# Token lists by slot from products of marked blocks and rows, and half of the result clears moved into the attention stage

## Chip, cores and metric

The kernel runs on one core of one Trainium2 chip. The metric is the device time of one execution in microseconds (us); the figure for a version is the median of its runs. TensorE is called PE, VectorE DVE, ScalarE ACT, GpSimd POOL and SyncE SP, as in the profile. PEld is PE's weight load.

## What is computed

One encoder layer on 2048 tokens of width 1024: RMS norm, one input projection, a bidirectional gated DeltaNet group (4 heads) beside a bidirectional attention group (8 query heads, 2 key/value heads, width 64), the output projection, and then a mixture of experts. The last part is what matters here:

```python
gate = gp_top * pf_top / jnp.sum(pf_top, axis=-1, keepdims=True)
expert = g_sel * EXPERTS_PER_GROUP + e_loc          # top 1 group of 4, top 2 experts of its 8
...
n_blocks = -(-(n_assign + N_EXPERTS * (ROUTE_BLOCK - 1)) // ROUTE_BLOCK)      # 64 blocks of 128 slots
...
dest = pad_start[e_sorted] + (jnp.arange(n_assign) - count_start[e_sorted])
x_buf = jnp.zeros((n_blocks * ROUTE_BLOCK, D), h.dtype).at[dest].set(xf[tok_sorted])
...
y_buf = lax.map(one_block, (x_buf.reshape(n_blocks, ROUTE_BLOCK, D), block_expert)).reshape(-1, D)
y = y_buf[dest] * gate_sorted[:, None].astype(h.dtype)
out = jnp.zeros((T, D), h.dtype).at[tok_sorted].add(y)
```

Each token has two slots (2048 x 2 = 4096 of 8192), each expert a whole number of 128-slot blocks. A final RMS norm follows.

## The kernel before, in words

The kernel is a row of stages, and between two stages all engines meet: `Stage.__exit__` (L55, L56) clears the stage's semaphores and lets every engine wait for every other. Inside a stage each engine has a program of its own, and semaphores order them. In the order of time the stages are the token and feature projections, `gated_delta`, `attention`, `mix_out`, `route`, `experts` and `combine`.

**`attention`** first turns and splits the keys (a block of its own, in which POOL clears the array `probs_T`, L1272), and then runs over 16 tiles of 128 queries. SP loads `w_out` (4 MB) and then, for each tile, waits until the queries of an earlier tile were turned and issues the two loads of the following tile's queries (`load_queries`, L1247). Its queue has nothing else to do. PE, DVE and ACT do the scores, the exponentials and the weighted sums.

**`route`** works out, from the router's logits, each token's two slots. SP loads four constants, writes 32.5 KB of zeros to the DRAM array `scratch_slot_token` (L1863), and then loads the up and down weights of experts 0 and 1 (`load_second`). DVE has one long chain in which each instruction waits for the one before it. It comes to `dest` (L1939): 128 partitions x 32 columns, the slot of token `t*128+p` for its k-th expert. After that, the same chain goes on with the small table that steers the next stage (L1941 to L1971). PE's two products in this stage count the tokens of each expert (L1986, L1987). POOL waits for `dest` and then writes the token's number into its slot in DRAM by scattered transfers, one for each of the 32 columns, with two in flight:

```python
for t in range(TILES):
    for k in range(TOP_K):
        if n >= 2:
            pool.wait_ge(scattered[n % 2], 16 * (n // 2))
        pool.indirect_dma_start(dr["slot_token"], bass.IndirectOffsetOnAxis(ap=dest[:, k, t:t + 1], axis=0),
                                tokens[:, t:t + 1], None).then_inc(scattered[n % 2], 16)
```

The stage ends when the last of them has landed. A slot that no token has keeps the number 0.

**`experts`** runs over the blocks of slots that are in use; with this input there are 47 (0 to 46). For a block, POOL loads its 128 token numbers from `scratch_slot_token` into `row_tokens` (L2159), waits for them, and gathers the 128 rows of `scratch_h` (L2162). PE turns the rows (L2308), ACT and DVE split them and the weights each into two parts (L2178, L2257, L2184, L2261), and PE multiplies (L2320). ACT stores the block's result to `scratch_y`. POOL prepares block b as soon as PE has turned the rows of block b-2. SP first walks a loop over all 64 blocks and, for those not in use (17 here), writes 512 KB of zeros to `scratch_y` (L2133); then it loads the weights of the next experts, each once the slot that it goes into has been read (L2020).

**`combine`** gathers, for each token, its two rows of `scratch_y`, weighs them, adds the residual and norms.

Of the kernel before, what the change touches and what calls it, by code (L numbers as in the profile page):

```python
# [1215 lines left out]
def attention(nc, top, dr, w_out):  # L1216
# [13 lines left out]
    with ExitStack() as ctx:  # L1230
# [17 lines left out]

        with ExitStack() as pre:
# [9 lines left out]
            with nc.Block() as block:  # L1259
# [564 lines left out]
def route(nc, top, dr, logits, dest, gate, table, weights):  # L1824
# [5 lines left out]
    with ExitStack() as ctx:  # L1830
# [3 lines left out]
        iota, before, ones = sb("iota", [P, 64]), sb("before", [P, P]), sb("ones_f", [P, P])  # L1834
        tokens = sb("token_ids", [P, TILES], I32)
# [17 lines left out]
        consts_in, cleared, chain, act_done, counted = sem("f_consts"), sem("f_cleared"), sem("f_dve"), sem("f_act"), sem("f_counted")  # L1853
        marks = {n: sem(f"f_{n}") for n in ("group_diff", "fine_diff", "counts", "dest")}
        scattered = [sem(f"f_scattered{k}") for k in range(2)]

        with nc.Block() as block:
            @block.sync
            def _(sp):
# [3 lines left out]
                sp.dma_start(dr["slot_token"], dr["c_slot0"]).then_inc(cleared, 16)  # L1863
# [3 lines left out]
            def _(dve):  # L1867
# [71 lines left out]
                dve.tensor_copy(dest[:, :, :], col[:, 0:TOP_K, :]).then_inc(marks["dest"], 1)  # L1939
# [30 lines left out]
                link(ts(eb[:, 3:4], incl[0:1, N - 1:N], -16.0, 16.0 * N_BLOCKS, ALU.mult, ALU.add))  # L1970
                link(dve.tensor_copy(table[:, BT_STORES, 0:4], eb[:, 0:4]))  # L1971
# [16 lines left out]

            @block.gpsimd
            def _(pool):  # L1990
                pool.wait_ge(cleared, 16)
                pool.wait_ge(marks["dest"], 1)
                n = 0
                for t in range(TILES):
                    for k in range(TOP_K):
                        if n >= 2:
                            pool.wait_ge(scattered[n % 2], 16 * (n // 2))
# [562 lines left out]
```

## Time and profile before

| | |
|---|---|
| Median of 3 runs | 3520.91 us (3517.69 to 3531.01) |
| Profiled execution, its own time | 3520.54 us |
| Its span in the profile | 3519.0 us |
| TensorE's mean granted clock | 0.949 of full speed |

The profile is that of one execution. Its own time is 1.5 us more than its span, and 0.4 us under the median. An instruction's row gives its start, its duration and, in brackets, how long its engine had been idle before it and what ended that.

### The profile page before, as it was taken

The page shows a single profiled execution, that of the slowest core. Times are in us where ns is not written, and L with a number is a line of the kernel's source. Part 1 is how long each engine was busy: PE and PEld are TensorE (multiplying, and loading weights), DVE is VectorE, ACT ScalarE, POOL GpSimd, SP SyncE. Part 2 cuts the span into 40 slices and gives each one's busy share as a digit, 9 for nine tenths or more (in the row PEclk, how much of TensorE's full clock was granted, in tenths as well). Part 3 has the DMA queues.
Part 4 walks back from the last instruction along what each step waited for, and adds up shares of the span by engine and source line. Part 5 has one row for each costly group of instructions (what it writes and reads, how often), then busy time and mean ns, then how long its engine had stood idle before and what let it go on. Part 6 is the DMA issues. An engine that isn't in the chain of part 4 may idle for free. (4 is left out here: it accounts for less than half of the span.)

```text
span 3519.0 us, 59019 instructions
## 1 busy us (share of the span) xinstructions
PE 3110.7 (88%) x19008; PEld 2653.5 (75%) x19008; DVE 2470.9 (70%) x3725; ACT 1961.0 (56%) x3437; POOL 546.9 (16%) x597
## 2 busy tenths in 40 slices
PE   7996999499999996999999999699359999999990
PEld 5774877389899985888888888588348888888870
DVE  4555655555555545888888888555459999999986
ACT  4443553234433444777777777322148888888872
POOL 0110000065555540000000000000221011111103
PEclk9998999699999998999999999899679999999995
DMA  4324122312112214000000000454357799977957
GB/s 145 113 91 146 50 83 78 98 41 79 60 60 67 82 37 109 16 18 12 15 18 12 15 12 7 139 182 179 136 166 273 252 335 396 365 277 272 378 185 304
DMA packets 283685, 466.71 MB, mean 133 GB/s; under 512 B 65445, under 2 KB 138149, under 8 KB 282554
## 3 DMA queue, kind: packets, MB, share of 16 engines
q1 hardware_dynamic: 256074, 375.76, 31.1%
q0 software_dynamic: 20736, 65.07, 5.2%
q10 hardware_dynamic: 6768, 24.64, 1.7%
q8 instruction: 44, 0.72, 0.1%
q14 instruction: 63, 0.52, 0.0%
HBM read 358.45 MB, written 107.00 MB: 132 GB/s over the span
## 5 line engine op out<-in xcount | busy, mean ns | idle before, releaser
L1462 DVE TENSOR_REDUCE row_max<-scores 128x1 f32<-128x512 f32 x512 | 351.3, 686 | 54.9 <-PE scores L1372 53.1
L1539 ACT ACTIVATE probs_T<-probs_turned 128x512 fp32r<-128x512 f32 x512 | 294.9, 612 | 163.6 <-PE probs_turned L1386 163.6
L1372 PE MATMUL scores<-kT,qT_tile 128*128 128x512 f32 x1024 | 358.1, 432 | 29.2 <-ACT probs L1531 27.8
L1473 DVE TENSOR_TENSOR probs_T<-probs_turned,probs_T 128x512 fp32r<-128x512 f32 x512 | 341.9, 684 | 34.8 <-ACT probs_T L1539 27.8
L1397 PE MATMUL pv<-probs_T,v_parts 128*128 128x256 f32 x2080 | 352.3, 292 | 0.0
L1531 ACT ACTIVATE probs<-scores,minus_max 128x512 f32<-128x512 f32 x512 | 344.2, 692 | 5.8 <-DVE minus_max L1468 5.8
L1386 PE MATMUL probs_turned<-ident_d,probs 128*128 128x128 f32 x2048 | 316.2, 277 | 7.0 <-DVE probs_T L1473 1.4
L1397 PEld LDWEIGHTS pv<-probs_T,v_parts 128*128 128x128 f32 x2080 | 293.6, 189 | 29.6 <-ACT o_by_channel L1548 10.6
L1386 PEld LDWEIGHTS probs_turned<-ident_d,probs 128*128 128x128 f32 x2048 | 239.1, 140 | 74.0 <-DVE probs_T L1473 39.0
L2257 DVE TENSOR_TENSOR w_piece_rest<-w_up_slots,w_piece_first 128x2048 fp32r<-128x2048 f32 x94 | 215.5, 2293 | 51.8 <-ACT w_piece_first L2178 51.8
L2178 ACT ACTIVATE w_piece_first<-w_gate_slots 128x2048 fp32r x94 | 180.9, 1924 | 123.1 <-issue 70.9
L2257 DVE TENSOR_TENSOR w_piece_rest<-w_down_slots,w_piece_first 128x2048 fp32r<-128x2048 f32 x94 | 215.1, 2290 | 20.3 <-ACT w_piece_first L2178 18.8
L2257 DVE TENSOR_TENSOR w_piece_rest<-w_gate_slots,w_piece_first 128x2048 fp32r<-128x2048 f32 x94 | 215.5, 2293 | 17.2 <-ACT w_piece_first L2178 14.5
L1372 PEld LDWEIGHTS scores<-kT,qT_tile 128*128 128x128 f32 x1024 | 156.7, 191 | 54.2 <-ACT probs L1531 51.7
L2178 ACT ACTIVATE w_piece_first<-w_down_slots 128x2048 fp32r x92 | 176.6, 1921 | 35.4 <-PE up_psum L2320 34.9
L2178 ACT ACTIVATE w_piece_first<-w_up_slots 128x2048 fp32r x94 | 180.0, 1915 | 0.0
L490 PE MATMUL proj_b<-x_first,w_first 128*128 128x512 f32 x384 | 156.6, 408 | 16.7 <-DVE x_rest L615 16.7
L1048 DVE TENSOR_TENSOR T_f<-T_f,bank_fb 128x256 f32<-128x256 f32 x80 | 33.7, 421 | 180.6 <-PE bank_fb L1144 124.9
L2320 PE MATMUL gate_psum<-w_piece_first,rows_T_first 128*128 128x512 f32 x376 | 151.9, 404 | 2.7 <-DVE rows_T_rest L2261 2.7
L2320 PE MATMUL down<-w_piece_first,hidden_T_first 128*128 128x512 f32 x376 | 151.4, 403 | 2.7 <-ACT y_block L2199 2.7
L490 PE MATMUL proj_b<-x_first,w_rest 128*128 128x512 f32 x384 | 152.8, 398 | 0.0
L490 PE MATMUL proj_b<-x_rest,w_first 128*128 128x512 f32 x384 | 152.3, 397 | 0.0
(456 smaller groups left out, 7587.5 us busy)
## 6 DMA issues: line engine op xcount, KB each, us to landing
w_gate_slots<-in_w_gate SPq DMA_DIRECT2D x32, 2048.0 KB, 12.7
w_up_slots<-in_w_up SPq DMA_DIRECT2D x32, 2048.0 KB, 15.7
w_down_slots<-in_w_down SPq DMA_DIRECT2D x32, 2048.0 KB, 9.4
scratch_y<-y_block ACTq DMA_DIRECT2D x47, 512.0 KB, 6.3
scratch_y<-zeros_g SPq DMA_DIRECT2D x17, 512.0 KB, 6.5
x_in<-in_x SPq DMA_DIRECT2D x16, 512.0 KB, 4.0
scratch_xT<-xT_tile POOLq DMA_DIRECT2D x16, 512.0 KB, 4.5
scratch_feat<-features SPq DMA_DIRECT2D x8, 1024.0 KB, 4.1
```

Source lines behind the costliest of these rows:

```text
L490: ins = pe.matmul(out, w[:, b % 2, k, :], x[:, k, c * 512:(c + 1) * 512], start=k == 0 and x is x_first and w is w_first, stop=k == KD - 1 ...
L1048: dve.tensor_tensor(x, x, change, ALU.subtract).then_inc(t_ready[d].sem, 1)
L1372: ins = pe.matmul(sc[:, c, :], qT[:, j, h, :], kT[:, h // GROUP, part, c * 512:(c + 1) * 512], start=part == 0, stop=part == 1)
L1386: ins = pe.transpose(tr[:, c % TB, q, :], prob[:, h % 2, (4 * c + q) * P:(4 * c + q + 1) * P], ident[:, :])
L1397: ins = pe.matmul(po[:, 0:2 * P], v_parts[:, t, 2 * m // GROUP, :], pT[:, m % 2, part, t, :, :].rearrange("p a b -> p (a b)"), start=t == ...
L1462: own.mark(dve.tensor_reduce(peak[:, h % 2, c:c + 1], sc[:, c, :], AX.X, ALU.max))
L1473: dve.tensor_tensor(part_of(h, 1, c), tr[:, c % TB, :, :], part_of(h, 0, c).bitcast(F32), ALU.subtract).then_inc(parts_ready.sem, 1)
L1531: act.activation(prob[:, h % 2, c * 512:(c + 1) * 512], sc[:, c, :], ACT.Exp, bias=bias[:, h % 2, 1:2], scale=SCALE, accum_out=row_sum[:, ...
L1539: act.activation(part_of(h, 0, c), tr[:, c % TB, :, :], ACT.Copy).then_inc(first_ready.sem, 1)
L2178: act.activation(w_first[:, place(b, j, x), :], src, ACT.Copy).then_inc(w_rounded, 1)
L2257: dve.tensor_tensor(w_rest[:, at_place, :], src, w_first[:, at_place, :].bitcast(F32), ALU.subtract).then_inc(ready.sem, 1)
L2320: ins = pe.matmul(out, x, w[:, at_place, cols:cols + 512], start=start and n == 0, stop=stop and n == 2)
```

## The change

Token numbers stay on the chip. From `dest`, DVE takes the block (shift by 7 bits) and the row (lowest 7 bits) of each of the 32 columns. For each column it marks the block among 64 and multiplies the mark by the token's number, and it marks the row among 128. PE then multiplies, for each column, the marked rows (128 x 128, the stationary side) with the marked blocks (128 x 64) and sums all 32 products in `slot_tokens_sum`. The result has a row of the block on each partition and a block in each column, and DVE copies it as integers to `slot_tokens`. POOL's scattered transfers and the clearing of `scratch_slot_token` go. In `experts` POOL copies one column of `slot_tokens` to `row_tokens` in place of the load from DRAM.

The clears of `scratch_y` move as well. SP, in `attention`, writes 1 MB of zeros with each tile: blocks 32 to 63 in all, whether in use or not. The loop over the 64 blocks goes from `experts`, with the table entry that counted its stores and the final wait for them. The zeros have 1024 columns now and not 256, and POOL sets them ahead of `probs_T`.

```diff
 attention:
+        zeros, zeros_set, zeroed = sb("zeros_d", [P, D_MODEL]), sem("d_zeros"), sem("d_zeroed")
...
                 def _(pool):
+                    pool.memset(zeros[:, :], 0.0).then_inc(zeros_set, 1)
                     pool.memset(pT[:, 1].bitcast(F32), 0.0)
...
                         load_queries(sp, *following(i, j))
+                    sp.dma_start(dr["y"].rearrange("(t a p) w -> t p a w", p=P, a=2)[bass.ds(i * 2 + (j + N_BLOCKS // 4), 1)].rearrange("o p a w -> (o p) a w"),
+                                 zeros[:, :].unsqueeze(1).broadcast_to([P, 2, D_MODEL])).then_inc(zeroed, 16)
...
                 sp.dma_start(w_out[:, :, :], dr["w_out"].rearrange("(k p) n -> p k n", p=P)).then_inc(w_out_in, 16)
+                sp.wait_ge(zeros_set, 1)
                 rounds(sp, None, tile)
                 sp.wait_ge(w_out_in, 16)
+                sp.wait_ge(zeroed, 16 * (N_BLOCKS // 4))
 route:
-        iota, before, ones = sb("iota", [P, 64]), sb("before", [P, P]), sb("ones_f", [P, P])
-        tokens = sb("token_ids", [P, TILES], I32)
+        iota, before, ones = sb("iota", [P, P]), sb("before", [P, P]), sb("ones_f", [P, P])
+        tokens = sb("token_ids", [P, TILES])
...
-                sp.dma_start(dr["slot_token"], dr["c_slot0"]).then_inc(cleared, 16)
                 weights.load_second(sp)
...
-                dve.tensor_copy(dest[:, :, :], col[:, 0:TOP_K, :]).then_inc(marks["dest"], 1)
+                link(dve.tensor_copy(dest[:, :, :], col[:, 0:TOP_K, :]))
+                flat = lambda x: x.rearrange("p k t -> p (k t)")
+                link(ts(slot_int[:, 0, :], flat(dest[:, :, :]), 7, None, ALU.logical_shift_right))
+                own.mark(ts(slot_int[:, 1, :], flat(dest[:, :, :]), P - 1, None, ALU.bitwise_and))
+                own.wait()
+                link(dve.tensor_copy(slot_part[:, :, :], slot_int[:, :, :]))
+                marked = in_block[:, :, :, :].rearrange("p k t b -> p (k t) b")
+                link(tt(marked, slot_part[:, 0, :].unsqueeze(2).broadcast_to([P, ROWS, N_BLOCKS]),
+                        iota[:, 0:N_BLOCKS].unsqueeze(1).broadcast_to([P, ROWS, N_BLOCKS]), ALU.is_equal))
+                for k in range(TOP_K):
+                    own.mark(tt(in_block[:, k, :, :], in_block[:, k, :, :], along(tokens[:, :], N_BLOCKS), ALU.mult))
+                own.wait()
+                for k in range(TOP_K):
+                    half = slice(k * TILES, (k + 1) * TILES)
+                    tt(in_row[:, half, :], slot_part[:, 1, half].unsqueeze(2).broadcast_to([P, TILES, P]),
+                       iota[:, :].unsqueeze(1).broadcast_to([P, TILES, P]), ALU.is_equal).then_inc(marks["rows"], 1)
...
-                link(ts(eb[:, 3:4], incl[0:1, N - 1:N], -16.0, 16.0 * N_BLOCKS, ALU.mult, ALU.add))
-                link(dve.tensor_copy(table[:, BT_STORES, 0:4], eb[:, 0:4]))
+                link(dve.tensor_copy(table[:, BT_STORES, 0:3], eb[:, 0:3]))
+                dve.wait_ge(placed, 1)
+                link(dve.tensor_copy(slot_tokens[:, :], by_slot[:, :]))
...
+                for k in range(TOP_K):
+                    pe.wait_ge(marks["rows"], k + 1)
+                    for t in range(TILES):
+                        n = k * TILES + t
+                        ins = pe.matmul(by_slot[:, :], in_row[:, n, :], in_block[:, k, t, :], start=n == 0, stop=n == ROWS - 1)
+                ins.then_inc(placed, 1)
-            @block.gpsimd
...
 experts:
-                last = last_block(sp)
-                sp.wait_ge(zeros_set, 1)
-                with sp.Fori(0, N_BLOCKS) as b:
-                    with sp.If(b >= last + 1):
-                        sp.dma_start(tile_rows(dr["y"], b).rearrange("p (a w) -> p a w", w=ZW),
-                                     zeros[:, :].unsqueeze(1).broadcast_to([P, D_MODEL // ZW, ZW])).then_inc(zeroed, 16)
...
-                all_zeroed = sp.value_load(table[0:1, BT_STORES, 3:4], min_val=0, max_val=16 * N_BLOCKS)
-                sp.sem_inc(sp_settled, 1)
-                sp.wait_ge(zeroed, all_zeroed)
...
-                    pool.dma_start(ids[:, j, :], tile_rows(dr["slot_token"], b)).then_inc(ids_in[j], 16)
-                    pool.wait_ge(ids_in[j], k)
+                    pool.tensor_copy(ids[:, j, :], slot_tokens[:, at_block(b)]).then_inc(ids_ready.sem, 1)
+                    pool.wait_ge(*ids_ready.now(b))
...
-                dve.memset(zeros[:, :], 0.0).then_inc(zeros_set, 1)
```

## Rows read from the trace of the kernel before

**Rows 1.** Windows of attention's tiles, `route` and `experts`; columns as in the first line.

```profile
core 0: us, PE busy (x) PEld busy (x) DVE busy (x) ACT busy (x) POOL busy (x), PEclk, DMA share, GB/s
1376.00:2226.00 850.00, 816.62 (x5519) 696.50 (x5517) 739.67 (x1500) 650.63 (x1624) 8.14 (x15) 1.00 0.06 14
2498.80:2576.50 77.70, 3.78 (x4) 1.17 (x4) 29.68 (x98) 2.06 (x4) 32.21 (x32) 0.52 0.31 111
2576.50:3443.60 867.10, 839.60 (x3956) 696.55 (x3956) 752.00 (x424) 669.76 (x471) 96.72 (x96) 0.98 0.81 295
```

**Rows 2.** Timeline of `route` from `dest` to its end: start, duration, engine, line.

```profile
2526.45 0.18 DVE L1939 CAST dest<-columns_f 128x32 int32<-128x32 f32 x1
2526.54 2.27 DVE L1941 TENSOR_TENSOR block_compare<-blocks_upto,iota 1x2048 f32<-1x2048 f32 x1
2527.51 2.22 POOL L1998 DMA_INDIRECT scratch_slot_token<-token_ids,dest  x1 [298.86 <-DVE dest L1939]
...
2536.87 0.16 DVE L1971 CAST block_table<-block_expert 1x4 int32<-1x4 f32 x1
...
2570.28 0.97 POOL L1998 DMA_INDIRECT scratch_slot_token<-token_ids,dest  x1 [1.21 <-DMA scratch_slot_token<-token_ids,dest]
2576.45 0.34 SPq L2128 DMA_DIRECT2D ident_g<-c_ident  x1
```

**Rows 3.** Groups by line in `route`: POOL's scatter, and a small integer operation.

```profile
L1998 POOL DMA_INDIRECT scratch_slot_token<-token_ids,dest x32 | 32.2, 1007 | 310.4 <-DVE dest L1939 298.9 <-issue 6.4 <-DMA scratch_slot_token<-token_ids,dest 5.1
...
L1928 DVE TENSOR_SCALAR expert_blocks_int<-expert_blocks_int 128x32 int32<-128x32 int32 x1 | 0.2, 182 | 0.0
```

**Rows 4.** Groups by line in `experts`: a DVE operation over 1024 columns.

```profile
L2261 DVE TENSOR_TENSOR rows_T_rest<-rows_turned,rows_T_first 128x1024 fp32r<-128x1024 f32 x47 | 57.3, 1219 | 4.8 <-ACT rows_T_first L2184 4.8
```

**Rows 5.** Timeline: a 64-column product at full clock; the last router products, at half.

```profile
2226.33 0.66 PE L1406 MATMUL pv_folded<-two_identities,o_by_channel 128*128 128x64 f32 x4 [0.47 <-ACT o_by_channel L1548]
...
2493.96 3.63 PE L1803 MATMUL router<-w_router,h_T 128*128 128x36 f32 x16 [1.11 <-ACT h_T L1685]
```

**Rows 6.** Windows of one us, in which the granted clock has just risen.

```profile
2517.00:2518.00 1.00, 0.00 (x0) 0.00 (x0) 0.86 (x5) 0.00 (x0) 0.00 (x0) 0.94 1.04 383
...
2592.00:2593.00 1.00, 1.00 (x5) 0.83 (x4) 1.00 (x1) 0.47 (x1) 0.66 (x1) 0.89 0.00 0
```

**Rows 7.** Timeline from the end of `mix_out` to the start of `route`.

```profile
2497.62 0.20 ACT L1690 ACTIVATE logits<-router 128x36 f32<-128x36 f32 x1 [3.72 <-PE router L1803]
2498.82 0.35 SPq L1861 DMA_DIRECT2D iota<-c_iota  x1
```

**Rows 8.** Timeline of the start of `experts`.

```profile
2576.97 0.59 POOL L2159 DMA_DIRECT2D row_tokens<-scratch_slot_token  x1 [5.72 <-POOLq L56]
2580.18 0.99 POOL L2162 DMA_INDIRECT rows<-scratch_h,row_tokens  x1 [2.62 <-DMA row_tokens<-scratch_slot_token]
2584.57 1.94 PE L2308 MATMUL rows_turned<-ident_g,rows 128*128 128x128 f32 x8 [67.77 <-DMA rows<-scratch_h,row_tokens]
...
2601.09 0.50 PE L2320 MATMUL up_psum<-w_piece_first,rows_T_first 128*128 128x512 f32 x1 [1.29 <-DVE w_piece_rest L2257]
2601.76 23.91 SPq L2133 DMA_DIRECT2D scratch_y<-zeros_g  x17
2609.43 0.66 PE L2315 MATMUL hidden_turned<-ident_g,hidden 128*128 128x128 f32 x4 [1.97 <-DVE hidden L2266]
```

**Rows 9.** Waits in `experts`: POOL for PE, in us, times, longest.

```profile
POOL row_tokens L2159 <- PE rows_turned L2308: 516.4, 46, 15.2
```

**Rows 10.** A window at the middle of `experts`.

```profile
2900.00:3000.00 100.00, 100.00 (x476) 83.23 (x475) 90.81 (x52) 80.41 (x56) 13.74 (x12) 1.00 1.04 397
```

**Rows 11.** DMA issues: KB of each, median us from issue to landing.

```profile
scratch_feat<-features SPq DMA_DIRECT2D x8, 1024.0 KB, 4.1
```

**Rows 12.** Timeline of attention's first block.

```profile
1336.69 6.92 POOL L1272 MEMSET probs_T<- 128x8192 f32 x1 [41.40 <-POOLq L56]
1352.77 1.91 ACT L1286 ACTIVATE v_parts<-v_in 128x2048 fp32r<-128x2048 f32 x1 [19.50 <-DMA v_in<-scratch_v]
```

More of the change, by code:

```diff
@@ L1821, with route @@
 W_DMAS = 16
-def route(nc, top, dr, logits, dest, gate, table, weights):
+def route(nc, top, dr, logits, dest, gate, table, slot_tokens, weights):
     G, E, N = N_GROUPS, PER_GROUP, N_EXPERTS
@@ L1852, in route @@
         rank, tot = ps("rank_in_tile", [P, TILES, N]), ps("tile_totals", [P, TILES, N])
-        consts_in, cleared, chain, act_done, counted = sem("f_consts"), sem("f_cleared"), sem("f_dve"), sem("f_act"), sem("f_counted")
-        marks = {n: sem(f"f_{n}") for n in ("group_diff", "fine_diff", "counts", "dest")}
-        scattered = [sem(f"f_scattered{k}") for k in range(2)]
+        by_slot = ps("slot_tokens_sum", [P, N_BLOCKS])
+        consts_in, chain, act_done, counted = sem("f_consts"), sem("f_dve"), sem("f_act"), sem("f_counted")
+        marks = {n: sem(f"f_{n}") for n in ("group_diff", "fine_diff", "counts", "rows")}
+        placed = sem("f_placed")
         with nc.Block() as block:
@@ L1987, in _ @@
                 pe.matmul(tot[:, :, :].rearrange("p t e -> p (t e)"), ones[:, :], rows, start=True, stop=True).then_inc(counted, 1)
-            @block.gpsimd
[L1990 to L1997, printed above, removed]
-                        pool.indirect_dma_start(dr["slot_token"], bass.IndirectOffsetOnAxis(ap=dest[:, k, t:t + 1], axis=0),
-                                                tokens[:, t:t + 1], None).then_inc(scattered[n % 2], 16)
-                        n += 1
-                for x in range(2):
-                    pool.wait_ge(scattered[x], 16 * (n // 2))
+                for k in range(TOP_K):
[4 more added lines that the diff above has]
+                ins.then_inc(placed, 1)
 class ExpertWeights:
@@ L2045, in load_second, with experts @@
                 self.load(sp, which, e, e)
-def experts(nc, top, dr, table, weights):
+def experts(nc, top, dr, table, slot_tokens, weights):
     PIECE = KD * FF // 2
@@ L2164, in _ @@
                 for b in range(2):
-                    gather(b, b, 16)
-                block_loop(pool, last_block(pool), lambda b, j: gather(b + 1, 1 - j, of_parity(b + 1, 1 - j)))
+                    gather(b, b)
+                block_loop(pool, last_block(pool), lambda b, j: gather(b + 1, 1 - j))
             @block.scalar
@@ L2492, in build @@
                     with Stage(nc) as stage:
-                        route(nc, stage, dr, logits, dest, gate, table, weights)
+                        route(nc, stage, dr, logits, dest, gate, table, slot_tokens, weights)
                 if until > 6:
                     with Stage(nc) as stage:
-                        experts(nc, stage, dr, table, weights)
+                        experts(nc, stage, dr, table, slot_tokens, weights)
                 if until > 7:
@@ L2523, in constants @@
     out["c_level"] = np.array(level, f).transpose(2, 1, 0, 3).copy()
-    out["c_iota"] = np.broadcast_to(np.arange(64, dtype=f), (P, 64)).copy()
-    out["c_slot0"] = np.zeros((SLOTS + P, 1), np.int32)
-    out["c_tokens"] = (np.arange(TILES)[None, :] * P + p[:, None]).astype(np.int32)
+    out["c_iota"] = np.broadcast_to(np.arange(P, dtype=f), (P, P)).copy()
+    out["c_tokens"] = (np.arange(TILES)[None, :] * P + p[:, None]).astype(f)
     return out
```

13 lines of the change are left out of this document (7 added, 6 removed).

## The prediction

> **What bounds the kernel now.** I read the stages first, in windows cut at their ends [rows 1]. In attention's 16 tiles PE is busy for 816.6 of 850 us; in `experts` for 839.6 of 867.1 us. Those stages are PE's. `route` is another matter: it takes 77.7 us, in which PE works for 3.8, DVE for 29.7 and POOL for 32.2, and the DMA engines are used to 0.31. It is a chain of short steps, and its time is that of whichever step is last.
>
> Next the timeline shows which step that is [rows 2]. `dest` is done at 2526.63. DVE then makes the table and is done at 2537.03. POOL's first scattered transfer starts at 2527.51, the last at 2570.28, and `experts` begins with SP's load at 2576.45. So for 39 us only POOL works. The group of POOL's line [rows 3] says what at: 32 transfers of 1.007 us, with 11.5 us of idle time between them (6.4 of issue, 5.1 of waiting for landings). What counts in this change is therefore what replaces the stretch from 2526.63 to 2576.45, which is 49.8 us.
>
> **The change part by part.**
>
> *The scatter goes.* Without it nothing holds `route` but DVE, PE and what the barrier costs.
>
> *DVE's new work, ahead of the table.* Shift and mask are 128x32 integer operations; the row of one has 0.182 us [rows 3], 0.21 with its link. The conversion of 64 columns I take at 0.25. That is 0.7 us. Marking the blocks is one operation with 32 x 64 = 2048 outputs per partition. L1941 is of the same form, both inputs broadcast: 2.27 us, 2.3 with its link [rows 2]. Two multiplications over 1024 columns: 2 x 1.22 [rows 4], 2.45. Two row marks over 2048 columns: 2 x 2.27 = 4.5. In all 10.0 us, so the table starts at 2536.6 in place of 2526.54. The table took 10.5 us and loses one step on a single element, which I take at 0.17, just under the 0.18 of the small operation: it ends at 2546.9. The last copy, 128x64 out of PSUM, I take at 0.3 with its link: 2547.2, if PE is done.
>
> *PE's new work, beside the table.* Each float32 product shows in this trace as two passes, so 32 products are 64 passes. They may start when the first row marks are there: 2526.63 + 0.7 + 2.3 + 2.45 + 2.27 = 2534.4, and the second half is never short of input, since its marks come 2.3 us later. Nearest price: four passes of 64 columns at the full clock take 0.66 us, start to end [rows 5], which is 0.13 to 0.165 each. At half clock, 16 router passes of 36 columns took 3.63 us, 0.23 each [rows 5]; I take 0.26, twice the 0.13. PE will have been idle for 17 us, since before 2517 [rows 6], and starts at half clock. From a cold start in `experts` (PE from 2584.57 [rows 8]) the granted clock rose at about 2592.1 [rows 6], after 7.5 us; after the counting products it had risen by 2517 [rows 6]. With 7.5 us at 0.26, 29 passes are done, and the other 35 take 4.6 us: PE ends at 2546.5. At half clock throughout it is 16.6 us, to 2551.0. So PE and DVE finish within a us of each other, and I let DVE's copy end at 2547.2. Bounds: 2547 (the table alone) to 2551.3.
>
> *The barrier.* From the end of ACT's last instruction in `mix_out` to SP's first in `route` are 1.0 us [rows 7]. At the end of `route` 5.2 us lie between the end of POOL's last issue and SP's first instruction [rows 2], but they hold the landing of that transfer. I take 1.0; 5.2 is the upper bound, and nothing was seen below 1.0. `experts` then begins at 2548.2 and not at 2576.45: **28.2 us less**.
>
> *Token numbers for the first block.* POOL's load of the first 128 numbers is issued at 2576.97 and the gather of the rows at 2580.18, 3.2 us later; PE waits for these rows until 2584.57 [rows 8]. The trace has no small POOL operation. From above, a clear of 8192 columns took 6.92 us [rows 12], and 3.2 us is what the load cost; from below, zero. The copy has one column, so I take 0.7 us with its wait: **2.5 us less** (0 to 3.2). ACT's and DVE's first weight splits are done before PE's rows and don't hold this back. For every other block POOL works ahead: it waited 516.4 us in 46 waits for PE [rows 9], and the saving is hidden there, so nothing.
>
> *The clears leave `experts`.* They took SP from 2601.8 to 2625.7 [rows 8], and no engine waits for them; the next weights can be loaded earlier than before, and a stage in which PE is busy for 100.00 of 100 us [rows 10] isn't short of weights. Zero, covered by PE's work. If the bubbles of PE in the first blocks, 1.29 us before 2601.09 and 1.97 us before 2609.43 [rows 8], were due to this traffic, up to 3.3 us would come on top.
>
> *The clears enter `attention`.* 16 stores of 1 MB, one per 53 us tile. The DMA share there is 0.06 [rows 1], and such a store lands in 4.1 us [rows 11]. On SP's queue each stands behind the loads of its own tile's queries and ahead of the next tile's, which are issued 53 us later. `w_out` and the loads for tiles 1 and 2 go out at the start, with two stores among them; tile 2's are needed two tiles later. The last store is issued with tile 15's queries, far ahead of the stage's end, so SP's new wait releases at once. POOL's extra clear of 1024 columns is an eighth of 6.92, 0.9 us: it then ends at 1344.5, and the other engines start only at 1352.77, when `v_in` has landed [rows 12]. Zero for all of this.
>
> **Sum:** 28.2 + 2.5 = 30.7 us. 3520.54 - 30.7 = 3489.8; the profiled execution lies 0.4 us under the median of 3520.91, so I forecast a median of **3490 us**, 0.9% less. A measurement of this kernel can tell about 0.5%, 17.6 us, from no change.
>
> **Rivals.**
>
> 1. *PE or the barrier takes the place of the scatter.* The clock stays at half for all 64 passes (2551.3 and not 2547.2: 4 us), and the barrier costs up to 4 us more. For it: PE is cold at the start, and the two ends are close. Against: [rows 6] show it rise in such stretches. 3490 + 4 = 3494; with both, 3498. Chance 0.17.
>
> 2. *More is gained.* The clears' traffic was behind PE's bubbles in the first blocks: another 3.3 us, 3486.5. For it: bubbles and clears stand close together. Against: each bubble there ends with DVE or ACT, not with a DMA. Chance 0.12.
>
> 3. *Slower: attention pays for the clears.* The place is each of 16 tiles; the mechanism is that the store of 1 MB holds a query load or takes SBUF or memory from the engines. If a tile were longer by the store's whole 4.1 us [rows 11], that is 16 x 4.1 = 66 us, and 3490 + 66 = 3556. From 0.8 us a tile the gain is under 0.5%, from 1.9 us it is gone, from 3.0 us a tile the kernel is slower by over 0.5%. Against: in `experts` PE is busy for 100.00 of 100 us while the DMA engines are used to 1.04 of their span at 397 GB/s [rows 10]. Chance 0.02; another 0.03 for 0.8 to 3 us a tile, which would be the band of no change (about 3505 at 1 us a tile).
>
> 4. *Slower: POOL's copy stops DVE.* DVE has 9.2 us idle in 100 [rows 10], 1.7 us in a block of 18.4. If each copy held DVE for more than that, DVE would be the bound; to be slower by over 0.5% it takes 1.7 + (30.7 + 17.6)/47 = 2.7 us per block. At the 3.2 us that the load took, 47 x (3.2 - 1.7) = 70 us are lost, 3560. Against: it is one column. Chance 0.01. The Trainium skill, page "SBUF — State Buffer", section "SBUF: two separate sides", has such a rule: VectorE and GpSimd share a port pair under an exclusive lock, and a VectorE operation with two SBUF inputs and a GpSimd operation that reads SBUF shut each other out for the whole instruction. By it DVE waits for as long as the copy takes, and the copy may wait for one of DVE's operations over 2048 columns. No row of before shows the pair, as POOL there only issues transfers.
>
> **How the numbers follow.** The forecast has 0.65, the rivals 0.17, 0.12, 0.05 and 0.01. The range goes from 3484 (rival 2 and a copy for nothing) to 3500 (rival 1 with both its parts, or one of them beside a first gather that gains nothing). Faster by over 0.5% is all but rivals 3 and 4: 0.94. Within 0.5%: 0.03. Slower: 0.03.
>
> **What would show it.** Right: `experts` begins 49 to 50 us after `route` begins, with DVE's copy out of PSUM as the last step, started at once or after under 1 us of waiting for PE; POOL's first gather 1 us after the stage's start; `experts` and `combine` of the old length, less 2.5 us; attention's tiles at 53 us. Wrong: DVE waits over 2 us for `slot_tokens_sum`; over 3 us from DVE's copy to SP's first load; DVE idle time with POOL's copy as its cause; or a longer attention stage, with query loads that end PE's waits.

## The result and the profile after

| | before | after |
|---|---|---|
| Median of 5 runs | 3528.65 us (3517.69 to 3531.01) | 3497.02 us (3490.92 to 3503.17) |
| Profiled execution, its own time | 3520.54 us | 3494.58 us |
| Its span | 3519.0 us | 3492.9 us |

The ratio is 0.9922, interval 0.9905 to 0.9938: 27.5 us less out of 3528.65, between 22 and 34. The forecast was 3489.8 / 3520.54 = 0.9913, inside that interval. The median after lies inside my range; counted from the comparison's own before, 3528.65 - 27.5 = 3501.1, it is 1 us past the upper end. The two profiled executions differ by 26.0 us, where the sum said 30.7.

The first view is again the stages, in windows cut at their ends (columns: stretch, its length, busy time of each engine, granted clock, DMA share, GB/s):

```profile
1376.00:2226.00 850.00, 816.37 (x5514) 696.45 (x5513) 740.70 (x1501) 652.31 (x1627) 8.18 (x15) 1.00 0.11 34
2500.50:2551.20 50.70, 17.58 (x68) 14.91 (x68) 38.83 (x106) 2.06 (x4) 0.00 (x0) 0.53 0.46 170
2551.20:3417.30 866.10, 841.86 (x3956) 698.33 (x3956) 751.96 (x423) 670.04 (x471) 157.83 (x96) 0.98 0.78 285
```

Against [rows 1], `route` went from 77.6 to 50.7 us. POOL's 32.2 us of work in it are gone, PE's went from 3.8 to 17.6. `attention` has the same busy times at a DMA share of 0.11 in place of 0.06, and `experts` is 1.1 us shorter. The timeline of the same stretch as [rows 2], in the kernel after (start, duration; in brackets the idle time before it and what ended that):

```profile
2528.07 0.18 DVE L1951 CAST dest<-columns_f 128x32 int32<-128x32 f32 x1
...
2528.94 2.29 DVE L1959 TENSOR_TENSOR block_marked<-slot_part,iota 128x2048 f32<-128x2048 f32 x1
2531.27 2.36 DVE L1962 TENSOR_TENSOR block_marked<-block_marked,token_ids 128x1024 f32<-128x1024 f32 x2
2533.66 4.49 DVE L1966 TENSOR_TENSOR row_marked<-slot_part,iota 128x2048 f32<-128x2048 f32 x2
2536.01 13.92 PE L2021 MATMUL slot_tokens_sum<-block_marked,row_marked 128*128 128x64 f32 x64 [17.59 <-DVE row_marked L1966]
...
2547.58 0.16 DVE L1998 CAST block_table<-block_expert 1x3 int32<-1x3 f32 x1
2550.04 0.23 DVE L2000 CAST slot_tokens<-slot_tokens_sum 128x64 int32<-128x64 f32 x1 [2.30 <-PE slot_tokens_sum L2021]
2551.21 0.34 SPq L2146 DMA_DIRECT2D ident_g<-c_ident  x1
```

DVE's new work takes 9.9 us, from 2528.25 to 2538.15, where 10.0 were priced. The table ends at 2547.74. Then DVE waits 2.30 us for PE, whose 64 passes took 13.92 us, 0.215 each. From the end of DVE's copy (2550.27) to SP's first instruction are 0.94 us. The windows at the beginning and end of PE's work show why it took that long:

```profile
2536.00:2538.00 2.00, 1.99 (x10) 1.99 (x10) 2.00 (x1) 0.00 (x0) 0.00 (x0) 0.50 0.00 0
...
2548.00:2550.00 2.00, 1.93 (x10) 1.74 (x9) 0.00 (x0) 0.00 (x0) 0.00 (x0) 0.50 0.00 0
```

The granted clock was 0.50 of full, the lower of its two levels (1.2 GHz), from first to last. I had let it rise after 7.5 us. The start of `experts`, same view as [rows 8]:

```profile
2551.24 0.18 POOL L2168 COPY row_tokens<-slot_tokens 128x1 int32<-128x1 int32 x1 [321.15 <-POOLq L56]
2552.34 1.03 POOL L2171 DMA_INDIRECT rows<-scratch_h,row_tokens  x1 [0.93 <-POOL row_tokens L2168]
2556.77 1.94 PE L2316 MATMUL rows_turned<-ident_g,rows 128*128 128x128 f32 x8 [6.84 <-DMA rows<-scratch_h,row_tokens]
...
2561.08 0.80 PE L2328 MATMUL gate_psum<-w_piece_first,rows_T_first 128*128 128x512 f32 x1 [2.37 <-DVE rows_T_rest L2270]
...
2574.03 0.50 PE L2328 MATMUL up_psum<-w_piece_first,rows_T_first 128*128 128x512 f32 x1 [1.27 <-DVE w_piece_rest L2266]
...
2582.36 0.66 PE L2323 MATMUL hidden_turned<-ident_g,hidden 128*128 128x128 f32 x4 [1.99 <-DVE hidden L2275]
```

PE has its first rows 5.56 us after the stage begins; before it was 8.12. That is the 2.56 us I had priced at 2.5, though not part by part: from the copy's start to the gather are 1.10 us, where the load took 3.21 and I had priced 0.7, and the other 0.5 us comes from POOL's first instruction, 0.03 us after the stage's start and not 0.52. The bubbles that rival 2 put down to the clears (1.29 and 1.97 us) are still there, 1.27 and 1.99 us, both ended by DVE, with no clear in this stage. In three windows of 2 us around the second bubble one sees what takes part of the gain away:

```profile
2581.20:2583.20 2.00, 0.84 (x6) 0.75 (x7) 2.00 (x3) 0.14 (x1) 0.00 (x0) 0.96 0.81 249
2583.20:2585.20 2.00, 2.00 (x6) 1.59 (x5) 1.91 (x2) 2.00 (x2) 0.00 (x0) 0.50 1.01 390
2585.20:2587.20 2.00, 2.00 (x7) 1.55 (x6) 1.61 (x1) 0.26 (x1) 0.00 (x0) 0.69 0.92 354
```

After the bubble PE goes on at half clock for 3.4 us, though it had reached the full one before. The kernel before had the same bubble without such a stretch behind it; the section on the start of `experts` comes back to this.

### The profile page after: what moved, and what is told of

It reads as the page before. It is cut to its first block and busy times, and to the rows that moved or that the text cites. A ratio compares the mean times of both kernels' runs of the same rounds, so it can differ in the third digit from the quotient of the medians.

```text
span 3492.9 us, 58805 instructions
## 1 busy us (share of the span) xinstructions
PE 3126.1 (89%) x19072; PEld 2668.7 (76%) x19072; DVE 2481.3 (71%) x3732; ACT 1962.3 (56%) x3437; POOL 576.1 (16%) x566
## 5 line engine op out<-in xcount | busy, mean ns | idle before, releaser
L1405 PEld LDWEIGHTS pv<-probs_T,v_parts 128*128 128x128 f32 x2080 | 293.5, 189 | 29.3 <-ACT o_by_channel L1556 10.5
L2266 DVE TENSOR_TENSOR w_piece_rest<-w_up_slots,w_piece_first 128x2048 fp32r<-128x2048 f32 x94 | 215.5, 2293 | 54.2 <-ACT w_piece_first L2187 54.2
L2266 DVE TENSOR_TENSOR w_piece_rest<-w_gate_slots,w_piece_first 128x2048 fp32r<-128x2048 f32 x94 | 215.6, 2293 | 17.0 <-ACT w_piece_first L2187 14.1
L2168 POOL COPY row_tokens<-slot_tokens 128x1 int32 (+1 forms) x48 | 50.5, 1052 | 929.8 <-PE rows_turned L2316 608.6
L1369 POOL DMA_DIRECT2D scratch_o_att<-o_tile x16 | 8.7, 545 | 875.9 <-DVE o_tile L1496 875.9
## 6 DMA issues: line engine op xcount, KB each, us to landing
w_gate_slots<-in_w_gate SPq DMA_DIRECT2D x32, 2048.0 KB, 13.1
w_up_slots<-in_w_up SPq DMA_DIRECT2D x32, 2048.0 KB, 15.3
```

The lines of the kernel that those rows point to most:

```text
L1405: ins = pe.matmul(po[:, 0:2 * P], v_parts[:, t, 2 * m // GROUP, :], pT[:, m % 2, part, t, :, :].rearrange("p a b -> p (a b)"), start=t == ...
L2168: pool.tensor_copy(ids[:, j, :], slot_tokens[:, at_block(b)]).then_inc(ids_ready.sem, 1)
L2266: dve.tensor_tensor(w_rest[:, at_place, :], src, w_first[:, at_place, :].bitcast(F32), ALU.subtract).then_inc(ready.sem, 1)
```

## The experiments

There are twelve runs: eleven kernels and, as e3, the kernel after once more. e5 to e11 have one execution each, so nothing is read from their totals. The totals of one kernel vary by 5 to 20 us, with up to 11 us of it in a stage that no version touches (last section), so I read stage lengths, from SP's first load in a stage to its first in the next, and use the totals as a check. All in us, worked out from each kernel's timeline; "clock" is the time from the start of `experts` to the rise of the granted clock to full, and "again" the time for which it fell back to half later in the first 60 us of the stage:

| kernel | attention | route | experts | clock | again | combine |
|---|---|---|---|---|---|---|
| before | 896.1 | 77.6 | 867.2 | 15.8 | 0 | 75.4 |
| after | 896.7 | 50.7 | 866.1 | 14.7 | 3.4 | 75.6 |
| e1 clears moved | 897.0 | 80.4 | 869.5 | 18.5 | 3.4 | 75.4 |
| e2 tokens on chip | 898.1 | 50.7 | 866.6 | 12.8 | 0 | 74.9 |
| e3 after, again | 897.0 | 50.8 | 864.0 | 13.1 | 0 | 75.3 |
| e4 best | 898.2 | 45.1 | 866.6 | 15.3 | 3.4 | 75.2 |
| e5 products twice | 897.1 | 64.3 | 866.0 | 14.7 | 3.4 | 75.5 |
| e6 PE warm | 898.0 | 50.0 | 865.2 | 13.6 | 3.4 | 75.7 |
| e7 clears of all | 897.7 | 50.8 | 866.9 | 15.9 | 3.4 | 75.9 |
| e8 POOL heavy | 898.2 | 50.6 | 900.9 | 21.5 | 3.4 | 75.5 |
| e9 half ahead | 896.4 | 48.8 | 866.5 | 15.1 | 3.4 | 76.1 |
| e10 one pass | 896.3 | 48.9 | 866.0 | 14.3 | 3.4 | 75.6 |
| e11 warm start | 897.2 | 50.7 | 863.0 | 8.1 | 0 | 75.8 |
| e12 best, warm | 897.4 | 44.9 | 864.3 | 6.2 | 3.4 | 75.7 |

### The two parts of the change alone

**e1** is the kernel before with only the clears moved, **e2** the kernel after with the clears back in `experts`; **e3** is the kernel after once more, with the same neighbours.

```diff
 e1, in before:
+ attention: the memset of zeros, one store of 1 MB per tile, the wait
- experts: with sp.Fori(0, N_BLOCKS) as b: with sp.If(b >= last + 1): ... zeroed
 e2, in after: the reverse
```

> Before, with the clears alone moved into attention; the scatter through DRAM stays. If the gain is route's alone, and the clears cost nothing in either place, the time is that of before within 3 us (ratio 0.999 to 1.001), attention stays at 896 to 897 us and experts at 867 us. If attention pays for the clears, it is longer by a us or more per tile (over 16 us). If the clears held back experts, experts is shorter than 867.2 us by up to 3.3 us (its first bubbles go).

> After, with the clears put back into experts. If the gain is route's alone: route 50 to 51 us and experts about 866 us as in after, ratio to before 0.992 to 0.993, equal to after within 0.1%. If moving the clears bought part of it: route still 51 us, but experts 867 us or more and 1 to 3 us less gain.

> The changed kernel once more, beside the two halves on the same chip: ratio 0.992 to 0.993. With the two halves' gains it says whether they add up; by my theory 0 + 27 = 27 us.

Measured on one chip, beside a before of 3526.27: e1 3526.29 us, ratio 1.0002 (0.9989 to 1.0015); e2 3496.43, 0.9921 (0.9907 to 0.9936); e3 3491.60, 0.9909 (0.9892 to 0.9926). So all that can be told from no change comes from the tokens. e3 is the kernel after once more: 34.7 us less here, 27.5 in the first comparison. What moving the clears is worth by itself can't be told from zero (e1's interval allows 4 us less to 5 more). Beside the tokens it may be worth a few us: e2's and e3's intervals overlap, but each of e2's five times (3495.07 to 3499.78) is longer than each of e3's four (3490.43 to 3494.99), and `experts` takes 866.6 us in e2 and 864.0 in e3, at nearly the same clock. In e2's profile PE had one bubble that after hasn't, while the DMA engines were full (the timeline's line, and the window around it). The third fence is the timeline of the kernel before at the same step, the second block's:

```profile
2601.78 0.66 PE L2329 MATMUL hidden_turned<-ident_g,hidden 128*128 128x128 f32 x4 [1.79 <-DVE hidden L2280]
```

```profile
2600.00:2605.00 5.00, 3.22 (x16) 2.75 (x17) 4.53 (x4) 2.91 (x3) 0.00 (x0) 1.00 1.07 391
```

```profile
2628.11 0.66 PE L2315 MATMUL hidden_turned<-ident_g,hidden 128*128 128x128 f32 x4 [0.76 <-DVE hidden L2266]
```

The two kernels with clears in `experts` have this bubble, 0.76 us long in before and 1.79 in e2; of the twelve without them only e8, with its POOL copies, has one there (0.45 us). So the clears are its likely cause; no run shows what they held up. For rival 2 as I had put it the answer is plain: without clears in `experts` the two bubbles that it named stayed in e1, 1.28 and 1.97 us. That e1's stage was 869.5 us, longer than before's 867.2, says nothing of the clears, since its clock rose 2.7 us later and fell back once. One miss in e1: its `route`, where no line was changed, took 80.4 and not 77.6 us. The scatter's waits for landings came to 9.1 us against 5.1 in [rows 3]; a chain of transfers has a spread of its own.

### What twice the clears cost attention

**e7** also clears blocks 0 to 31 there, two stores of 1 MB with each tile.

```diff
+ sp.dma_start(<rows i * 2 + j of the same view>, zeros...).then_inc(zeroed, 16)
-                sp.wait_ge(zeroed, 16 * (N_BLOCKS // 4))
+                sp.wait_ge(zeroed, 2 * 16 * (N_BLOCKS // 4))
```

> After, with a second store of 1 MB with each tile in attention (blocks 0 to 31 are cleared too, and written over later): 32 MB in place of 16 in the stage. If the clears are hidden there, attention stays at 896.5 to 898.5 us. If after's attention held a small price of the clears (0.5 us more than before in the two profiles, no more than the runs differ), twice the clears add as much again; a real price of 0.1 us per store would show as 1.6 us.

`attention` took 897.7 us. The stretch of [rows 1] in e1 and in e7:

```profile
1376.00:2226.00 850.00, 816.71 (x5513) 696.47 (x5512) 739.97 (x1500) 651.06 (x1625) 8.15 (x15) 1.00 0.11 34
```

```profile
1376.00:2226.00 850.00, 814.26 (x5452) 692.75 (x5452) 739.13 (x1492) 648.04 (x1619) 8.15 (x15) 0.99 0.17 59
```

Neither 16 nor 32 MB of clears show in it. The stage is 896.1 us without a clear and 896.3 to 898.2 in all eleven kernels with 16 MB of them (e2, without any, had 898.1), so rival 3 is refuted: with its 4.1 us a tile the stage would be 66 us longer, and with its least, 0.8 us a tile, 13 us. One store lands in 5.5 us in after, 7.1 in e7.

### What PE's passes cost in route

**e5** repeats all 32 products into the same sum, started anew. **e6** puts 16 products of 512 columns (32 passes; its expectation speaks of 13), whose results nobody reads, ahead of them. **e9** marks blocks and rows in halves, so that the first 32 passes can run while DVE marks the second half. **e10** is e9 with the marks in fp32r, for which a product is one pass: 32 in place of 64.

```diff
 e5, behind the loop of the products:
+                for n in range(ROWS):
+                    ins = pe.matmul(by_slot[:, :], in_row[:, n, :], in_block[:, n // TILES, n % TILES, :], start=n == 0, stop=n == ROWS - 1)
 e6, ahead of it:
+                for x in range(16):
+                    pe.matmul(spin[:, :], before[:, :], rows, start=True, stop=True)
 e9, DVE, in place of the whole marks:
+                for k in range(TOP_K):
+                    half = slice(k * TILES, (k + 1) * TILES)
+                    <blocks of this half; times token; rows of this half, marks["rows"] + 1>
 e10, e9 and:
+        in_block, in_row = sb("block_marked", ..., F32R), sb("row_marked", [P, ROWS, P], F32R)
```

> After, with all 32 products of the token numbers done a second time (the first sum is thrown away, the result is the same). If PE is last at the end of route, the stage grows by the whole price of 64 more passes: 13.7 us at the half clock's 0.215 us each, so route is 64.4 us. If the clock rises in the second 14 us, the passes after it take about 0.13 us or less and the stage grows by 8 to 12 us. If PE weren't the last (the table were), the growth would be less by the distance between the two ends, 2.3 us the other way: none here.

> After, with 13 products of 512 columns on PE between its counting products and the token numbers, into a bank of their own that nobody reads. If the half clock is what made PE last, the granted clock rises during them, the 64 passes take 7 to 8.5 us in place of 13.9, PE is done before the table, DVE's copy doesn't wait, and route is 48.3 to 48.6 us (50.7 in after). If the clock falls back or doesn't rise with these 64-column passes, route stays at 50.7.

> After, with DVE's marks made half by half (blocks, token numbers and rows of the first 16 columns, then of the second 16), everything still in float32. PE's first product starts 5.3 us after dest and not 7.8, the 64 passes keep their 0.215 us, and PE ends 2.3 to 2.5 us earlier, beside the table's end: route is 48.3 to 48.8 us (50.7 in after). If DVE, not PE, set the end, route is 50.7.

> The same, and marks and products in fp32r: 32 passes in place of 64. PE ends long before the table, so the stage stays at the table's end, 48.3 to 48.6 us, the same as with two passes. Less than that would mean that the table isn't the bound.

e5: `route` took 64.3 us, 13.6 more for 64 more passes. They lie fully on the path, and the granted clock was 0.50 over the second set too, as its window shows:

```profile
2546.00:2560.00 14.00, 14.00 (x68) 14.00 (x67) 0.00 (x0) 0.00 (x0) 0.00 (x0) 0.50 0.01 1
```

So PE worked for 27 us without a bubble and stayed at the lower level. The 7.5 us after which the clock rises in `experts` [rows 6] were no property of the time worked. In e6 the products of 512 columns did bring the clock up; then PE had to wait for the marks. Its timeline, and below it four windows of 2 us:

```profile
2527.29 14.69 PE L2019 MATMUL spin<-assigned_both,before 128*128 128x512 f32 x32
...
2545.10 13.19 PE L2024 MATMUL slot_tokens_sum<-block_marked,row_marked 128*128 128x64 f32 x64 [3.12 <-DVE row_marked L1967]
```

```profile
2529.00:2531.00 2.00, 2.00 (x6) 0.89 (x5) 1.68 (x9) 0.00 (x0) 0.00 (x0) 1.00 1.06 410
...
2543.00:2545.00 2.00, 0.00 (x0) 0.00 (x0) 2.00 (x2) 0.00 (x0) 0.00 (x0) 1.00 0.00 0
2545.00:2547.00 2.00, 1.90 (x13) 1.90 (x13) 2.00 (x2) 0.00 (x0) 0.00 (x0) 0.73 0.00 0
2547.00:2549.00 2.00, 2.00 (x11) 2.00 (x11) 2.00 (x2) 0.00 (x0) 0.00 (x0) 0.50 0.00 0
```

The full clock outlasted the 3.12 us of idling and was gone 0.9 us into the 64-column passes (0.73 in a window of 2 us): they took 13.19 us together, only 0.7 less than cold. `route` had 50.0 us, and the expectation that a warm PE would hide itself missed. Whether the idle stretch or the kind of passes lost the clock, e6 alone doesn't separate. The kernel before shows that idling is enough: PE's counting products end there at 2516.81, no pass follows, and the clock falls within this window:

```profile
2520.00:2522.00 2.00, 0.00 (x0) 0.00 (x0) 1.69 (x10) 0.00 (x0) 0.00 (x0) 0.64 1.04 415
```

That is 3.8 us after PE's last pass; in e6 it was 3.9. What e5 shows is that the 64-column passes don't win the clock back. Whether they would keep it if PE came to them without a pause, no run tests.

e9 and e10 take the wait away without the clock. In e9 the 64 passes still take 13.92 us, but PE starts 2.2 us earlier after the stage's start, and DVE's copy has no wait in front of it. The timeline of e9:

```profile
2530.43 13.92 PE L2019 MATMUL slot_tokens_sum<-block_marked,row_marked 128*128 128x64 f32 x64 [15.39 <-DVE row_marked L1964]
...
2544.72 0.23 DVE L1998 CAST slot_tokens<-slot_tokens_sum 128x64 int32<-128x64 f32 x1
2545.88 0.34 SPq L2144 DMA_DIRECT2D ident_g<-c_ident  x1
```

In e10 the second 16 passes and DVE's copy are:

```profile
2535.49 3.62 PE L2020 MATMUL slot_tokens_sum<-block_marked,row_marked 128*128 128x64 f32 x16 [1.10 <-DVE row_marked L1965]
...
2545.06 0.23 DVE L1999 CAST slot_tokens<-slot_tokens_sum 128x64 int32<-128x64 f32 x1
```

`route`: 48.8 us in e9, 48.9 in e10, 1.8 to 1.9 less than after. In e9 PE ends 0.4 us before the copy, in e10 6 us before it, and the stage is the same: it is DVE's bound. The sum had 49.4 for it, with a table 0.8 us later than it was.

### Does POOL's copy lock DVE out?

**e8** gives POOL three more copies per block, 1024 columns each, whose results nobody reads.

```diff
+                    for x in range(3):
+                        pool.tensor_copy(<pool_out, 128x1024>, <ident, repeated>).then_inc(spun.sem, 1)
+                        pool.wait_ge(*spun.now(b, x + 1))
...
+                pool.wait_ge(consts_in, 16)
```

> After, with three copies of 1024 float32 columns on POOL ahead of each block's copy of its token numbers, each waited for (they copy the identity to an array that nobody reads). If DVE and POOL shut each other out for whole instructions, DVE's operations with two inputs in SBUF start later or take longer, up to the copies' own length (3 us or more a block against DVE's 1.7 us of idle time), and experts is over 30 us longer than 866. If they don't, DVE's 2.29 us operations keep their length and experts stays within 3 us of 866, as POOL has over 10 us to wait in each block.

`experts` took 900.9 us, 34.8 more. POOL's and DVE's groups in e8 (busy, mean ns of one | idle before, releaser) and PE's wait for DVE there (us, times, longest), and then DVE's and POOL's groups in after:

```profile
L2172 POOL COPY pool_out<-ident_g 128x1024 f32<-128x1024 f32 x141 | 365.1, 2589 | 209.9 <-PE rows_turned L2324 194.4 <-POOL pool_out L2172 15.5
...
L2274 DVE TENSOR_TENSOR w_piece_rest<-w_gate_slots,w_piece_first 128x2048 fp32r<-128x2048 f32 x91 | 239.6, 2633 | 3.5 <-ACT w_piece_first L2195 0.7
...
PE hidden_turned L2331 <- DVE hidden L2283: 21.3, 45, 1.7
```

```profile
L2266 DVE TENSOR_TENSOR w_piece_rest<-w_gate_slots,w_piece_first 128x2048 fp32r<-128x2048 f32 x94 | 215.6, 2293 | 17.0 <-ACT w_piece_first L2187 14.1
...
L2171 POOL DMA_INDIRECT rows<-scratch_h,row_tokens x48 | 107.3, 2236 | 38.9 <-POOL row_tokens L2168 38.9
L2168 POOL COPY row_tokens<-slot_tokens 128x1 int32 x44 | 49.8, 1131 | 596.0 <-PE rows_turned L2316 596.0
L2168 POOL COPY row_tokens<-slot_tokens 128x1 int32<-128x1 int32 x4 | 0.8, 189 | 333.8 <-POOLq L56 321.2 <-PE rows_turned L2316 12.7
```

With the large copies DVE's split takes 2.63 us and not 2.29, its idle time before this split falls from 17.0 to 3.5 us, and PE waits for DVE 45 times, 21.3 us in all, where after has one such wait of 2.0. POOL still waits 194 us for PE and so is not the bound in the later blocks: rival 4's mechanism exists. It is not all of the 34.8 us, though. Six copies stand ahead of the first two gathers, three of them ahead of the first, and PE has its first rows 13.0 us after the stage's start and not 5.6; this is 7.4 us, and the clock rises 6.8 us later. The Trainium skill, page "SBUF — State Buffer", section "SBUF: two separate sides", has it that the engine which starts first holds the shared port pair for the whole instruction; e8 agrees, with both engines stretched (DVE's split from 2.29 to 2.63 us, POOL's copy from 1.03 us at the shortest to 2.59 in the mean). With the change's own copy of one column DVE's mean is 2293 ns, and 2293 it was in the kernel before. It is the POOL side that pays: 1.13 us for a copy that takes 0.19 at the start, and 2.24 us for an issue of the gather. Both lie in POOL's 600 us of slack. The 44 slow copies are also those whose column is picked by a register, so the lock's share in them stays open.

### The start of experts

**e11** lets PE, while it waits for the first rows, multiply weights that have landed (three products of 512 columns, one of 256) into a result that is overwritten later.

```diff
+                pe.wait_ge(weights.gate_in[0], 16)
+                fill(512)
+                fill(512)
+                fill(256)
                 turn_rows(0, 0, 16)
+                fill(512)
```

> After, with three wide products (512, 512, 256 columns of float32 from the first gate weights) on PE ahead of the first turned rows in experts, and one (512) between the turning and the first gate product; nobody reads them. In six profiles so far the clock rose 12.6 to 18.2 us after the stage's start, and the rows of the fourth block were split at 58.6 to 64.1 us, later where the rise was later. If the half clock of the first block is what varies there, it rises by 10 us after the stage's start now, the fourth block's rows are split at 55 to 58 us, and experts is 861 to 863.5 us (864.0 to 866.9 in after's kind). If not, experts stays at 864 to 867, or is longer by the up to 3 us that the wide products stand in the way of the rows.

The clock rose 8.1 us after the stage's start, while PE turned the first rows, and `experts` took 863.0 us, 3.1 less than in after and inside the 861 to 863.5 expected. The window of the rise, and the timeline, which shows a price as well: the fill ran past the landing of the rows, so that PE turned them 0.8 us later than in after.

```profile
2568.00:2570.00 2.00, 1.49 (x6) 0.66 (x4) 0.27 (x1) 1.33 (x2) 0.48 (x2) 0.88 0.01 2
```

```profile
2562.30 4.63 PE L2362 MATMUL down<-w_gate_slots 128*128 128x512 f32 x6 [3.20 <-DMA ident_g<-c_ident]
2566.73 1.90 PE L2316 MATMUL rows_turned<-ident_g,rows 128*128 128x128 f32 x8
```

The columns "clock" and "again" of the table are the other half of the answer. Without the fill, and e8 aside, the rise varies from 12.8 to 18.5 us among kernels with the same PE program in this stage. And after and nine others fell back to half clock for 3.4 us, starting 30 to 36 us into the stage, while before, e2, e3 and e11 did not. The bubbles are nearly the same in both groups, so they alone don't decide it; what does, no run shows. The window of e3 behind the bubble that has the fall in after, and that of e12:

```profile
2581.50:2583.50 2.00, 2.00 (x10) 1.67 (x9) 1.52 (x3) 1.65 (x2) 0.00 (x0) 1.00 1.03 383
```

```profile
2584.50:2586.50 2.00, 2.00 (x7) 1.56 (x6) 1.66 (x2) 2.00 (x2) 0.00 (x0) 0.52 1.01 388
```

If a us at half clock loses half a us of PE's work, which is an estimate, the fall costs 1.7 us. After and e3 are the same kernel, with 14.7 and 13.1 in "clock" and a fall in after alone: 1.7 + 0.8 = 2.5 us by the estimate, and the stages differ by 2.1 (866.1 and 864.0). So of e11's 3.1 us against after, part is the fall that it doesn't have. Against e3, which has none either, e11 gains 1.0 us; e12 against e4, both with a fall, 2.3.

### A version that beats both

**e4** is e10 with two more cuts. The expert of each block comes from a comparison down a column, turned by one small product, in place of a comparison over 2048 elements on one partition and its sum; and the first two gathers take their numbers straight from `slot_tokens`. **e12** adds e11's fill.

```diff
-                link(tt(cmp[:, :, :], ... ALU.is_le))
-                link(dve.tensor_reduce(eb[:, :], cmp[:, :, :], AX.X, ALU.add))
+                link(tt(upto[:, :], incl[:, :], tokens[:, 0:1].broadcast_to([P, N]), ALU.is_le))
+                dve.tensor_reduce(eb_col[:, :], upto[:, :], AX.X, ALU.add).then_inc(column, 1)
+                pe.matmul(eb_row[:, :], eb_col[:, :], ident[:, 0:N_BLOCKS], start=True, stop=True).then_inc(laid, 1)
...
+                    if early(b, 2):
+                        source = slot_tokens[:, b:b + 1]
```

> Four edits on after: marks are made half by half so that PE starts 2.4 us earlier; marks and products in fp32r, so that a product is one pass and not two (32 passes at the 0.215 us of after are 6.9 us in place of 13.9); each block's expert comes from a compare over 32 columns on all partitions and one small product that lays the column down as a row, in place of two DVE operations of 2.27 us; the first two gathers take their numbers from slot_tokens itself. By the theory that DVE's chain and PE's half clock share the end of route: DVE becomes the bound, its copy ends 15.5 to 16.5 us after dest and not 22.0, so route is 44.5 to 45.5 us (50.7 in after); PE's first rows in experts come 1.1 us earlier. Total 6 to 8 us less than after, ratio to before 0.990. If PE were not late any more for another reason (the copy waits for the table alone), one pass or two makes no difference, and only the 4.3 us of the table come.

> The four edits of the earlier version (route 45.1 us there) and the wide products at the start of experts together. Route 45.1 us, experts 861 to 863.5 us, so 8 to 10 us less than after, ratio to before 0.988 to 0.989, if the theory of the first block's clock holds; 5.6 us less than after, 0.9893 to 0.990, if it doesn't.

e4's timeline at the end of `route` and the first gather:

```profile
2549.54 3.62 PE L2024 MATMUL slot_tokens_sum<-block_marked,row_marked 128*128 128x64 f32 x16 [1.10 <-DVE row_marked L1969]
...
2554.51 0.23 DVE L2001 CAST slot_tokens<-slot_tokens_sum 128x64 int32<-128x64 f32 x1
2555.67 0.34 SPq L2149 DMA_DIRECT2D ident_g<-c_ident  x1
2556.53 1.02 POOL L2178 DMA_INDIRECT rows<-scratch_h,slot_tokens  x1 [315.52 <-POOLq L2177]
```

`route` takes 45.1 us, 5.6 less than in after: e10's 1.8, and two DVE operations of some 2.3 us each that gave way to short ones. The gather without a copy brought PE its first rows only 0.3 us sooner (5.26 us after the stage's start, not 5.56), where 1.1 were expected. Its issue starts 0.86 us after the stage does, against 1.13 in after, so most of that time passes without the copy too; why, the trace doesn't show (before's first plain load was issued after 0.52 us [rows 8]). The totals: e4 3488.01 us, ratio 0.9893 (0.9876 to 0.9910), e12 3486.53 us, 0.9904 (0.9891 to 0.9918), each beside the before of its own chip (3526.27 and 3520.10). Both beat before plainly. Against after the stage lengths show the 5.6 us in both profiles, while the intervals of the totals overlap. e12's `experts` took 864.3 us and missed its 861 to 863.5: its clock rose 1.9 us earlier than e11's, but it has the fall that e11 lacks. So of the fill I claim the earlier clock and 1 to 2 us.

## Why the prediction was right or wrong

*What bounds the stage: right.* The scatter's 39 us went, and what is left is DVE's chain, PE and the barrier. `route` lost 26.9 us of the 28.2.

*DVE's terms: right.* 9.9 us for 10.0, and the table was done 19.5 us after `dest` (2547.74 - 2528.25), where the sum has 20.3 (2546.9 - 2526.63). Most of the 0.8 us is in the table: 9.7 us, not the 10.5 less one step of 0.17.

*PE's term: the step that failed.* "With 7.5 us at 0.26, 29 passes are done, and the other 35 take 4.6 us" took a time from a stretch with other passes and made a rule of it: before both rises of [rows 6] PE was on products of 512 columns, the counting products from 2513.03 to 2516.81 and the gate products from 2588.88. Here the clock never rose; e5 shows it staying low for 27 us. The half-clock price was too high as well (0.215 and not 0.26), and this hid more than half of the error: 13.9 us came where 12.1 were forecast and 16.6 were the bound. DVE waited 2.30 us, and its copy ended 22.0 us after `dest` and not 20.6. That is the first part of rival 1 at about a third of its 4 us. My own mark for wrong, "DVE waits over 2 us for `slot_tokens_sum`", was met.

*The barrier: right*, 0.94 us against 1.0, and the 5.2 of the bound was the landing of a transfer.

*The first block: right in place, mis-sized in worth.* The rows came 2.56 us sooner, which is luck in part: the copy with its wait cost 0.4 us more than priced, and POOL started 0.5 us earlier. The stage gave 1.1 us in after's profile and 3.2 in e3's. The difference is the clock. Counted from PE's first rows it rose after 7.7 us in before, 7.6 in e3 and 9.2 in after, and in after it fell back once; by the estimate above that costs after 2.5 us. The sum carried 2.5 with a spread of 0 to 3.2; a spread of 2 us to either side for the clock, visible only across several profiles, was missing.

*The clears: right in `attention`*, and in `experts` right within what the totals can tell (e1: 1.0002). The timelines put a bubble of 0.76 us in before down to them, likely; the prediction doesn't list it. Rival 2 as stated is refuted by the bubbles that stayed, rival 3 by e1 and e7, rival 4 at this size by DVE's unchanged 2.29 us, though e8 shows its mechanism.

*The range.* By the spans of the two profiles 26.1 us were gained and not 30.7. Of the 4.6 that are missing `route` has 1.3 and `experts` 1.4; the other 1.9 are small differences in stages of the same code. What took the result to the range's edge was its base: the five runs of before have a median 7.7 us above that of the first three, and their spread of 13 us stood in the times shown. I let the range hold the doubts about the mechanism and none about the base. Its ends lie 2 us beyond the sums named for them (3490 - 3.3 - 0.7 = 3486 and 3498), and that is all the room it had. The same kernel gave 27.5 us in the first comparison and 34.7 as e3, with the forecast's 30.7 between them, so the totals alone could not have shown the step that failed; DVE's wait does.

## What to carry to other kernels

A chain of small transfers, each waited for, is a good thing to replace with dense work, even with 64 PE passes of almost only zeros; what then counts is whether the dense work is ready before the chain that runs beside it, so issue it in pieces. Price short bursts on PE at the low clock unless the same kind of passes shows otherwise in the trace. And when a change is worth under 1%, compare stage lengths of several profiles, and the granted clock in them, since an untouched stage can move the total by 11 us, two fifths of the gain here.

## What the hardware showed beyond that

The untouched `gated_delta` took 676.8 to 681.1 us in nine of the fourteen profiles and 687.6 to 688.3 in five (e4, e6, e7, e11, e12). The window of its main part, first in before and then in e4:

```profile
662.00:1336.00 674.00, 621.60 (x5556) 575.13 (x5556) 369.84 (x960) 263.20 (x565) 330.03 (x352) 0.97 0.20 64
```

```profile
662.00:1346.00 684.00, 632.65 (x5556) 585.01 (x5556) 360.62 (x960) 263.35 (x565) 339.50 (x352) 0.95 0.20 63
```

The same 5556 passes took 11 us more at a mean granted clock of 0.95 and not 0.97. This alone is as much as most of the spread among the runs. That PE stays at half clock through 27 us of gapless 64-column passes, yet had the full one in e6 when it had turned to products of 512 columns (0.53 in the 2 us from 2527, 1.00 from 2529), I had not expected either.
